# Half-height second products for the index scores, two heads side by side, and a fourth woven chunk in two groups

## The chip, the cores and the metric

The kernel runs on one core of a Trainium2 chip. The metric is the time of one execution on the device, in microseconds (us). Three timed runs of the kernel before gave 3226.47 to 3228.53 us, with a median of 3227.65. The engines are called TensorE (PE in the profile, its weight loads PEld), VectorE (DVE), ScalarE (ACT), GpSimd (POOL) and SyncE (SP, which issues most DMAs).

## The reference

One decoder block on an input x of 2048 tokens by 1024 features, all in float32. It has a projection into many parts, a convolution branch, a sparse attention branch, gates that mix the two, and a feed-forward part. What matters here is the "lightning indexer" that picks, for each query, the 256 keys that attention may use:

```python
q_idx = u_qi.reshape(B, L, N_HEADS, HEAD_DIM) * (D_IDX ** -0.5)      # 8 heads of 64
w_idx = u_wi * (H_IDX ** -0.5)
...
rel = jax.nn.relu(jnp.einsum('bqhd,bsd->bqhs', qib, k_idx))           # one block of 128 queries, all keys
score = jnp.einsum('bqh,bqhs->bqs', wb, rel).astype(jnp.float32)
score = jnp.where(causal[None], score, -jnp.inf)
_, idx = lax.top_k(score, topk)                                       # topk = 256
...
x = x + (jax.nn.silu(hf @ w_ffn_gate[layer]) * (hf @ w_ffn_up[layer])) @ w_ffn_down[layer]
```

All eight heads share one index key k_idx of 64 features. The last line is the feed-forward part, from which chunks are woven into the index stage.

## The kernel before, in words

**Stages.** The 2048 tokens are worked in four groups (g = 0 to 3) of 512 tokens, that is of four blocks of 128 queries. The list `ORDER` has the phases in order: A(0), C(0), then for each further group A(g), F(g-1), C(g), and F(3) at the end. A is the projection and the convolution branch, C is attention and the mixing, F is the feed-forward part. Each engine runs through this list with its own program; semaphores tie the engines together.

**Chunks.** Weights come in chunks of 1024 columns by 128 partitions. A product in near-float32 accuracy is made of three products in the chip's faster format fp32r: each operand is split into a high part and a low part, and high x high, low x high and high x low are added in PSUM (the low x low product is left out). So a chunk is 8 x 3 = 24 matmuls of 512 columns, in `col_chunk`, or step by step in `chunk_step`. The first time that a chunk is used it is "fresh": the raw weights land in RAW, ScalarE writes the high part (`hi`, L856), POOL the low part (`lo`, L621), and SyncE keeps both in DRAM. In later groups the split weights are loaded from there (L502). The chunks of F(0) are fresh; those of F(1) and F(2) are not.

**Index scores.** The index scores of a group are the last thing in phase A for groups 1 to 3; in group 0 they stand nearer to its beginning. The work is cut into units: one head of one query block against up to 512 keys (`units(b)`). Block b has (b + 1) x 128 keys; blocks 0 and 1 need no scores. Groups 0 to 3 have 16, 64, 96 and 128 units. The order is block, head, unit.

- QI holds per head the high part of the query in partitions 0 to 63 and the low part in 64 to 127. IH holds the key's high part twice (rows 0 to 63 and 64 to 127), IL the low part twice. One product with IH (L2129) and one with IL (L2130), each of 128 rows, make a unit's scores in one PSUM bank; the second adds the full query times the key's low part.
- ScalarE (`index_relus`, L1000) applies relu from the bank into one of four slots of TMP. It waits for the unit's second product, and for VectorE to have added the unit four before.
- VectorE (`index_rows`) multiplies by the head's weight and adds to the block's score row: L1536 for head 0, L1540 for the others, one unit after another.
- `idx_bank` gives the bank: six banks in turn for the first units, four later. `six_banks(g)` is the unit at which this changes; before, it is 67 in group 3. A unit's first product waits until the relu of the unit that had the bank before is done (`idx_held`).

**Weaving.** Between the units of groups 1 to 3 TensorE runs steps of the first chunks of the next F phase (L2024): `WOVEN` says how many chunks (3, 3 and 4 for groups 1, 2 and 3), and `woven_steps(g, n)` how many steps follow unit n. None stand before unit 4, and the last unit is followed by the 10 that are left. The third and fourth chunk use two of the six banks. After the last unit TensorE goes on with the rest of F (L2014 to L2016).

**What waits behind the sums.** In phase F, ScalarE first waits for all sums of the index scores (it needs TMP), then makes silu of the first gate chunk (L1240) and a copy of the first up chunk (L1248), and only then the high part of the fifth chunk of F(0). POOL multiplies the two (L775) and after that makes the fifth chunk's low part. VectorE's work after the sums is the search for each query's threshold.

The functions that the change touches:

## Time and profile before

| | |
|---|---|
| median of three timed runs | 3227.65 us |
| the profiled execution's own time | 3230.13 us |
| its span, from first to last instruction | 3228.3 us |
| mean granted clock of TensorE | 0.991 |
| TensorE busy | 3149.7 us, 98% |
| VectorE busy | 2001.1 us, 62% |
| ScalarE busy | 1312.5 us, 41% |
| GpSimd busy | 841.6 us, 26% |
| index stages on TensorE, groups 1, 2, 3 | 42.7, 57.0 and 77.5 us |

A matmul's duration reaches from its start to the modelled end of its results and overlaps the next one's, so the distance between two starts, not the duration, is what a matmul costs. The profile's "busy" counts any moment with at least one matmul under way. A weight load (PEld) is a separate instruction that comes before each matmul and mostly lies under the previous one. The granted clock is 1.0 at 2.4 GHz and 0.5 at 1.2 GHz.

### The profile page before, as it was taken

What the parts mean: (1) busy time and instruction counts of PE and PEld (TensorE: products, weight loads), DVE (VectorE), ACT (ScalarE), POOL (GpSimd) and SP (SyncE); (2) the same over time, 40 slices, a digit from 0 to 9 for tenths busy, and PEclk for the clock granted to TensorE, in tenths of its full rate; (3) what the DMA queues carried; (4) which work ended last, traced back from release to release, by engine and by line L of the source; (5) the groups of instructions that cost most, each with busy time, mean ns of one, the idle gap of its engine ahead of it and who ended that gap; (6) DMA issues with size and microseconds to landing.
All of it is one profiled execution on the core that took longest, in us unless ns stands there. A gap on an engine that the chain in (4) does not pass through costs nothing.

```text
span 3228.3 us, 41934 instructions
## 1 busy us (share of the span) xinstructions
PE 3149.7 (98%) x15075; PEld 2625.6 (81%) x15075; DVE 2001.1 (62%) x3438; ACT 1312.5 (41%) x2194; POOL 841.6 (26%) x732
## 2 busy tenths in 40 slices
PE   8998999999999999999999999999999999999998
PEld 7876788888888888888887888888888888888887
DVE  6987258688808447699995862769767688510001
ACT  4546421633337431351112854128676168420112
POOL 3642200166675000011313520000212325111213
PEclk9998999999999999999999999999999999999999
DMA  7984856699893656535555046553555510445554
GB/s 235 301 271 160 294 187 209 215 293 290 289 297 115 242 208 212 218 144 195 192 190 185 14 181 224 208 196 118 213 192 195 202 66 21 178 169 195 196 195 176
DMA packets 178673, 635.98 MB, mean 197 GB/s; under 512 B 11373, under 2 KB 96921, under 8 KB 116920
## 3 DMA queue, kind: packets, MB, share of 16 engines
q1 hardware_dynamic: 164160, 583.05, 52.1%
q10 hardware_dynamic: 14328, 50.42, 4.0%
q8 instruction: 121, 1.98, 0.2%
q14 instruction: 64, 0.52, 0.1%
HBM read 474.04 MB, written 159.38 MB: 196 GB/s over the span
## 4 chain that ended last, share of the span: by engine, by line
PE 81%; ACT 4%; DVE 3%; issue 2%; DMA 1%; POOL 0%; ACTq 0%; SPq 0%; POOLq 0%; DVEq 0%
PE PS L2079 19%; PE PS L2014 15%; PE PS L2016 15%; PE PS L2015 15%; PE PS L2265 3%; PE PS L2037 2%; PE PS L2129 2%; PE PS L2038 2%; PE PS L2130 2%; PE PS L2039 2%; PE PS L2024 1%; PE PS L2287 1%; PE PS L2288 1%; ACT probs L1126 1%; DVE probs L1824 1%
## 5 line engine op out<-in xcount | busy, mean ns | idle before, releaser
L2079 PE MATMUL PS<-WS,HT 128*128 128x512 f32 x2088 | 480.6, 389 | 5.7 <-POOL WS L621 5.7
L2079 PEld LDWEIGHTS PS<-WS,HT 128*128 128x128 f32 x2088 | 391.8, 188 | 87.8 <-issue 6.5
L1557 DVE TENSOR_SCALAR_CACHE_REDUCE flags<-W,cand 128x640 uint8<-128x640 f32 (+9 forms) x272 | 372.6, 1370 | 35.7 <-DVE cand L1592 27.8
L2014 PE MATMUL PS<-HF,WS 128*128 128x512 f32 x1008 | 392.3, 389 | 1.1 <-POOL WS L621 1.0
L2016 PE MATMUL PS<-HF,WS 128*128 128x512 f32 x1008 | 392.1, 389 | 0.0
L2015 PE MATMUL PS<-HF,WS 128*128 128x512 f32 x1008 | 392.1, 389 | 0.0
L621 POOL TENSOR_TENSOR WS<-RAW,WS 128x1024 fp32r<-128x1024 f32 x116 | 279.4, 2408 | 325.4 <-ACT WS L856 312.5
L775 POOL TENSOR_TENSOR TMP<-TMP 128x512 f32<-128x512 f32 x88 | 116.9, 1328 | 795.6 <-ACT TMP L1248 795.4
L2014 PE MATMUL PS<-HT,WS 128*128 128x512 f32 x816 | 321.0, 393 | 0.3 <-DVE HT L1372 0.3
L2016 PE MATMUL PS<-HT,WS 128*128 128x512 f32 x816 | 317.8, 389 | 0.0
L2015 PE MATMUL PS<-HT,WS 128*128 128x512 f32 x816 | 317.5, 389 | 0.0
L856 ACT ACTIVATE WS<-RAW 128x1024 fp32r<-128x1024 f32 x114 | 120.7, 1059 | 323.9 <-PE PS L2016 116.3
L2014 PEld LDWEIGHTS PS<-HF,WS 128*128 128x128 f32 x1008 | 189.2, 188 | 40.9 <-issue 1.7
L2016 PEld LDWEIGHTS PS<-HF,WS 128*128 128x128 f32 x1008 | 189.2, 188 | 39.3
L2015 PEld LDWEIGHTS PS<-HF,WS 128*128 128x128 f32 x1008 | 189.2, 188 | 39.2
L1917 DVE TENSOR_TENSOR XR<-PS,XR 128x1024 f32<-128x1024 f32 (+1 forms) x5 | 5.0, 1010 | 348.4 <-PE PS L2079 348.4
L1455 DVE SCALAR_TENSOR_TENSOR PS<-W,cw,PS 128x512 f32<-128x512 f32 x320 | 211.3, 748 | 0.0
L2265 PE MATMUL PS<-ident,probs 128*128 128x128 f32 x1088 | 179.5, 283 | 14.7 <-ACT probs L1126 10.0
L2079 PE MATMUL PS<-W,HT 128*128 128x512 f32 x792 | 185.7, 389 | 0.0
L1000 ACT ACTIVATE TMP<-PS 128x512 f32<-128x512 f32 (+3 forms) x304 | 155.5, 546 | 69.0 <-PE PS L2130 48.0
L2014 PEld LDWEIGHTS PS<-HT,WS 128*128 128x128 f32 x816 | 153.2, 188 | 33.4 <-issue 1.8
L2015 PEld LDWEIGHTS PS<-HT,WS 128*128 128x128 f32 x816 | 153.3, 188 | 32.2 <-issue 1.0
(318 smaller groups left out, 6499.1 us busy)
## 6 DMA issues: line engine op xcount, KB each, us to landing
WS<-split_weights_scratch SPq DMA_DIRECT2D x234, 1024.0 KB, 4.8
split_weights_scratch<-WS SPq DMA_DIRECT2D x116, 1024.0 KB, 5.0
W<-split_weights_scratch SPq DMA_DIRECT2D x114, 1024.0 KB, 4.8
RAW<-in_w_in SPq DMA_DIRECT2D x34, 512.0 KB, 6.0
RAW<-in_w_ffn_gate SPq DMA_DIRECT2D x22, 512.0 KB, 6.3
RAW<-in_w_ffn_up SPq DMA_DIRECT2D x22, 512.0 KB, 6.4
RAW<-in_w_ffn_down SPq DMA_DIRECT2D x22, 512.0 KB, 5.7
gate_b_scratch<-TMP ACTq DMA_DIRECT2D x32, 256.0 KB, 5.2
```

Source lines behind the costliest of these rows:

```text
L621: nc.gpsimd.tensor_tensor(out=WS[:, slot, 1, :], in0=RAW[:, slot, :], in1=WS[:, slot, 0, :].bitcast(f32), op=ALU.subtract).then_inc(w_lo, 1)
L775: nc.gpsimd.tensor_tensor(out=TMP[:, s, :], in0=TMP[:, s, :], in1=TMP[:, 2 + s, :], op=ALU.mult).then_inc(h_prod, 1)
L856: nc.scalar.activation(WS[:, slot, 0, :], RAW[:, slot, :], ACT.Copy).then_inc(w_hi, 1)
L1000: nc.scalar.activation(TMP[:, idx_done % 4, 0:w], PS[:, idx_bank(g, n), 0:w], ACT.Relu, scale=DH ** -0.5).then_inc(idx_relu, 1)
L1455: nc.vector.scalar_tensor_tensor(out=TAPSUM[:, c, :], in0=GLU[:, c, ds(k0 + i, ROWS)], scalar=cw[:, c, ds(k0 + i, 1)], in1=TAPSUM[:, c, :] ...
L1557: step(nc.vector.tensor_scalar(flags[:, 0:n], keys(g, t, 0, n), cand[:, t:t + 1].bitcast(f32), 0.0, op, ALU.add, accum_out=count[:, t:t + 1]))
L2014: mm(PS[:, bank, :], wh, src[:, 0, k, :], start=k == 0, stop=False)
L2015: mm(PS[:, bank, :], wh, src[:, 1, k, :], start=False, stop=False)
L2016: ins = mm(PS[:, bank, :], wl, src[:, 0, k, :], start=False, stop=k == KD - 1)
L2037: mm(o, split(c, 0)[:, at], src(0, k), start=k == 0, stop=False)
L2079: ins = mm(PS[:, 2 * t + half, :], lhs, split(c, w_part)[:, half * 512:(half + 1) * 512], start=first and part == 0 and w_part == 0, stop= ...
L2265: ins = nc.tensor.transpose(PS[:, 4 + k % 2, (2 * a + e) * P:(2 * a + e + 1) * P], prob(g, i, e)[:, (k0 + a) * P:(k0 + a + 1) * P], ident[ ...
```

## The change

Three things change.

1. **Half-height second products.** For odd heads, QI now holds the high part in partitions 64 to 127 and the low part in 0 to 63. The second product uses only the 64 rows with the query's high part: rows 0 to 63 for an even head, 64 to 127 for an odd one. The product of the two low parts, which the 128-row product had contained, is left out. The products of an even and an odd head use different halves of the array and different banks and are issued one behind the other.
2. **Batches.** The units come in a new order: for each pair of heads and each two pieces of 512 keys, a batch of four units (two heads by two pieces), or of two where one piece is left. TensorE does all first products of a batch, then the second ones in pairs, then the woven steps of its units. Group 0 has eight batches of two, group 1 sixteen of four, group 2 sixteen of four and sixteen of two, group 3 thirty-two of four. ScalarE's waits follow: relu 1 and 2 of a batch of four wait for the third second product. `six_banks` is rounded down to a multiple of 12: it is 24, 48 and 60 for groups 1, 2 and 3.
3. **Weaving.** Groups 1 and 2 weave four chunks (96 steps) instead of three (72).

```diff
--- before.py
+++ after.py
@@ -133,12 +133,12 @@
 
         return max((m for m in range(n) if idx_bank(g, m) == idx_bank(g, n)), default=-1)
 
-    WOVEN = (0, 3, 3, 4)
+    WOVEN = (0, 4, 4, 4)
 
     def six_banks(g):
 
         second = next(n for n in range(IDX_UNITS[g]) if 2 * 3 * KD in woven_steps(g, n))
-        return second - 3
+        return (second - 3) // 12 * 12
 
     def woven_bank(g, q):
 
@@ -198,6 +198,13 @@
 
         n = (b + 1) * P
         return [(s, min(512, n - s)) for s in range(0, n, 512)]
+
+    def idx_batches(b):
+
+        us = units(b)
+        for pair in range(HEADS // 2):
+            for u in range(0, len(us), 2):
+                yield [(2 * pair + e, s, w) for e in range(2) for s, w in us[u:u + 2]]
 
     IDX_UNITS = [sum(HEADS * len(units(b)) for b in blocks(g) if picks(b)) for g in range(GROUPS)]
     BITS = 31
@@ -965,7 +972,8 @@
                         for e in range(2):
                             h = 2 * (j % 4) + e
                             scale = 2.0 ** (h + 1) * DH ** -0.5 if j < 4 else 1.0
-                            nc.scalar.activation(dst[0:DH, h, :], PS[DH * e:DH * e + DH, q_bank(g, j), :], ACT.Copy,
+                            at = DH * e if j >= 4 else 0
+                            nc.scalar.activation(dst[at:at + DH, h, :], PS[DH * e:DH * e + DH, q_bank(g, j), :], ACT.Copy,
                                                  scale=scale).then_inc(q_hi, 1)
                         hi(c + 2, c % 2)
                         side_products(c - c0)
@@ -991,10 +999,11 @@
                         for b in blocks(g):
                             if not picks(b):
                                 continue
-                            for h in range(HEADS):
-                                for s, w in units(b):
+                            for batch in idx_batches(b):
+                                first = idx_done
+                                for m, (h, s, w) in enumerate(batch):
                                     n = idx_done - start
-                                    act.wait_ge(idx_psum, idx_done + 1)
+                                    act.wait_ge(idx_psum, first + (1 if m == 0 else len(batch) - 1 if m < len(batch) - 1 else len(batch)))
                                     if idx_done >= 4:
                                         act.wait_ge(idx_sum, idx_done - 3)
                                     nc.scalar.activation(TMP[:, idx_done % 4, 0:w], PS[:, idx_bank(g, n), 0:w],
@@ -1498,8 +1507,10 @@
                             h = 2 * (j % 4) + e
                             scale = 2.0 ** (h + 1) * DH ** -0.5 if j < 4 else 1.0
                             dve.wait_ge(q_hi, q_hi_at(g, j, e))
-                            ins = nc.vector.scalar_tensor_tensor(out=dst[DH:2 * DH, h, :], in0=PS[DH * e:DH * e + DH, q_bank(g, j), :],
-                                                                 scalar=scale, in1=dst[0:DH, h, :].bitcast(f32), op0=ALU.mult,
+                            at = DH * e if j >= 4 else 0
+                            ins = nc.vector.scalar_tensor_tensor(out=dst[DH - at:2 * DH - at, h, :],
+                                                                 in0=PS[DH * e:DH * e + DH, q_bank(g, j), :], scalar=scale,
+                                                                 in1=dst[at:at + DH, h, :].bitcast(f32), op0=ALU.mult,
                                                                  op1=ALU.subtract)
                         ins.then_inc(q_free, 1)
 
@@ -1527,20 +1538,21 @@
                                 chained(nc.vector.memset(keys(g, t, 0, n), 0.0))
                                 chained(nc.vector.tensor_scalar(keys(g, t, n - P, P), upper[:, :], 0.0, None, ALU.is_lt))
                                 continue
-                            nu = len(units(b))
-                            for h in range(HEADS):
-                                for u, (s, w) in enumerate(units(b)):
+                            added = {}
+                            for batch in idx_batches(b):
+                                for h, s, w in batch:
                                     dve.wait_ge(idx_relu, idx_done + 1)
                                     src = TMP[:, idx_done % 4, 0:w]
                                     if h == 0:
                                         nc.vector.tensor_scalar(keys(g, t, s, w), src, wi[:, t, h:h + 1], None,
                                                                 ALU.mult).then_inc(idx_sum, 1)
                                     else:
-                                        dve.wait_ge(idx_sum, idx_done - nu + 1)
+                                        dve.wait_ge(idx_sum, added[s])
                                         nc.vector.scalar_tensor_tensor(out=keys(g, t, s, w), in0=src, scalar=wi[:, t, h:h + 1],
                                                                        in1=keys(g, t, s, w), op0=ALU.mult,
                                                                        op1=ALU.add).then_inc(idx_sum, 1)
                                     idx_done += 1
+                                    added[s] = idx_done
                             dve.wait_ge(idx_sum, idx_done)
                             chained(nc.vector.tensor_tensor(out=keys(g, t, n - P, P), in0=keys(g, t, n - P, P), in1=upper[:, :], op=ALU.add))
                             if split_counts(g):
@@ -2113,9 +2125,10 @@
                         for t, b in enumerate(blocks(g)):
                             if not picks(b):
                                 continue
-                            for h in range(HEADS):
-                                for s, w in units(b):
-                                    n = idx_done - start
+                            for batch in idx_batches(b):
+                                first = idx_done - start
+                                for m, (h, s, w) in enumerate(batch):
+                                    n = first + m
                                     if g == 0 and n < 3:
                                         pe.wait_ge(q_free, 4 + 1 + 2 + n)
                                     if g == 0 and n == 3:
@@ -2125,12 +2138,19 @@
                                     held = idx_held(g, n)
                                     if held >= 0:
                                         pe.wait_ge(idx_relu, start + held + 1)
-                                    o, lhs = PS[:, idx_bank(g, n), 0:w], QI[:, h, t * P:(t + 1) * P]
-                                    mm(o, lhs, IH[:, s:s + w], start=True, stop=False)
-                                    mm(o, lhs, IL[:, s:s + w], start=False, stop=True).then_inc(idx_psum, 1)
-                                    idx_done += 1
+                                    mm(PS[:, idx_bank(g, n), 0:w], QI[:, h, t * P:(t + 1) * P], IH[:, s:s + w], start=True, stop=False)
+
+                                half = len(batch) // 2
+                                for u in range(half):
+                                    for e in range(2):
+                                        h, s, w = batch[u + half * e]
+                                        rows = slice(DH * e, DH * e + DH)
+                                        mm(PS[:, idx_bank(g, first + u + half * e), 0:w], QI[rows, h, t * P:(t + 1) * P],
+                                           IL[rows, s:s + w], start=False, stop=True).then_inc(idx_psum, 1)
+                                idx_done += len(batch)
+                                for n in range(first, first + len(batch)):
                                     if g > 0:
-                                        first = BASE["F", g - 1]
+                                        chunk0 = BASE["F", g - 1]
                                         for i in woven_steps(g, n):
                                             if i == 0 and h_done:
                                                 pe.wait_ge(sg_done, h_done)
@@ -2138,7 +2158,7 @@
                                                 pe.wait_ge(up_done, h_done)
                                             elif i == 2 * 3 * KD:
                                                 pe.wait_ge(idx_relu, start + six_banks(g))
-                                            chunk_step(first + i // (3 * KD), woven_bank(g, i // (3 * KD)), HF, i % (3 * KD))
+                                            chunk_step(chunk0 + i // (3 * KD), woven_bank(g, i // (3 * KD)), HF, i % (3 * KD))
                                     if g == 0:
                                         for i in early_steps(n):
                                             chunk_step(place_in(0, 0), conv_bank(0, 0), HT, i)
```

## Rows read from the trace of the kernel before

**Rows 1.** The page: busy us, share of the span, instructions of each engine.

```profile
PE 3149.7 (98%) x15075; PEld 2625.6 (81%) x15075; DVE 2001.1 (62%) x3438; ACT 1312.5 (41%) x2194; POOL 841.6 (26%) x732
```

**Rows 2.** Stretches: length, busy us of PE, PEld, DVE, ACT, POOL; PEclk, DMA share.

```profile
1360.20:1416.30 56.10, 56.07 (x260) 45.52 (x260) 55.75 (x99) 50.27 (x96) 0.00 (x0) 1.00 0.33 126
2186.60:2263.40 76.80, 75.92 (x349) 62.23 (x348) 76.37 (x133) 67.95 (x128) 0.00 (x0) 1.00 0.29 106
...
598.40:641.10 42.70, 41.91 (x201) 34.83 (x200) 39.23 (x66) 33.39 (x68) 7.37 (x3) 1.00 0.59 201
1357.70:1414.70 57.00, 56.97 (x265) 46.30 (x264) 54.84 (x98) 49.87 (x97) 0.00 (x0) 1.00 0.31 122
2184.10:2261.60 77.50, 76.62 (x353) 62.84 (x352) 75.27 (x132) 67.40 (x129) 0.00 (x0) 1.00 0.28 105
```

**Rows 3.** Timeline, group 3's last units: start, duration, instruction, [idle before, releaser].

```profile
2254.72 2.07 DVE L1540 SCALAR_TENSOR_TENSOR W<-TMP,wi,W 128x512 f32<-128x512 f32 x3
...
2254.89 1.93 ACT L1000 ACTIVATE TMP<-PS 128x512 f32<-128x512 f32 x3
2255.06 0.39 PE L2129 MATMUL PS<-IH,QI 128*128 128x512 f32 x1
2255.06 0.19 PEld L2130 LDWEIGHTS PS<-IL,QI 128*128 128x128 f32 x1
...
2255.54 0.19 PEld L2129 LDWEIGHTS PS<-IH,QI 128*128 128x128 f32 x1 [0.29 <-ACT TMP L1000]
2255.54 0.50 PE L2129 MATMUL PS<-IH,QI 128*128 128x512 f32 x1
```

**Rows 4.** Timeline of TensorE in group 3, around units of 128 and 384 columns, and the last steps.

```profile
2201.62 0.39 PE L2024 MATMUL PS<-HF,WS 128*128 128x512 f32 x1
...
2202.31 0.39 PE L2130 MATMUL PS<-IL,QI 128*128 128x512 f32 x1
...
2232.16 0.33 PE L2129 MATMUL PS<-IH,QI 128*128 128x384 f32 x1
2232.33 0.34 PE L2130 MATMUL PS<-IL,QI 128*128 128x384 f32 x1
...
2259.49 2.43 PE L2024 MATMUL PS<-HF,WS 128*128 128x512 f32 x10
```

**Rows 5.** Timeline near the start: from 128 rows to 44 and to 31.

```profile
14.10 0.42 PE L1992 MATMUL PS<-YS,W 128*128 128x128 f32 x1
14.45 0.28 PE L1978 MATMUL PS<-ident,W 44*128 44x44 f32 x1
...
14.45 0.16 PEld L1978 LDWEIGHTS PS<-ident,W 44*128 44x128 f32 x1 [0.22 <-issue]
14.66 0.14 PEld L1980 LDWEIGHTS PS<-ident,W 31*128 31x128 f32 x1
```

**Rows 6.** Group 0: its first products and VectorE's additions, first and last start.

```profile
L2129 PE MATMUL PS<-IH,QI x16: 334/389/497, 46.7 to 59.4; 128*128 128x384 f32 x8, 128*128 128x512 f32 x8
...
L1540 DVE SCALAR_TENSOR_TENSOR probs<-TMP,wi,probs x14: 617/684/2844, 52.5 to 65.6; 128x384 f32<-128x384 f32 x7, 128x512 f32<-128x512 f32 x7
```

**Rows 7.** Timeline around the end of group 1's index stage, by engine.

```profile
629.39 1.05 ACT L856 ACTIVATE WS<-RAW 128x1024 fp32r<-128x1024 f32 x1
...
642.70 0.60 ACT L1240 ACTIVATE TMP<-PS 128x512 f32<-128x512 f32 x1 [0.69 <-DVE W L1540]
...
645.18 2.40 POOL L621 TENSOR_TENSOR WS<-RAW,WS 128x1024 fp32r<-128x1024 f32 x1
...
641.13 0.39 PE L2014 MATMUL PS<-HF,WS 128*128 128x512 f32 x1
...
647.73 0.47 PE L2014 MATMUL PS<-HF,WS 128*128 128x512 f32 x1 [0.99 <-POOL WS L621]
```

**Rows 8.** A stretch, columns as in rows 2, at the start of group 2's attention.

```profile
1761.00:1764.00 3.00, 1.70 (x7) 1.27 (x7) 1.77 (x7) 2.56 (x6) 2.12 (x7) 0.69 0.83 280
```

**Rows 9.** Timeline of ScalarE: the first two relus of group 3.

```profile
2185.99 1.09 ACT L1000 ACTIVATE TMP<-PS 128x512 f32<-128x512 f32 x2 [21.07 <-PE PS L2130]
```

## Prediction

> **What bounds the kernel now.** I read the page's busy times first [rows 1]: TensorE works 98% of the span, so fewer TensorE cycles look like a plain saving. The table of stretches for the index stages says otherwise [rows 2]. From a group's first sum to its last, VectorE works 55.8 of 56.1 us in group 2 and 76.4 of 76.8 in group 3, and TensorE's busy time is as full in the same stretches. Both engines are loaded, and VectorE, which adds one unit after another, sets the pace. The timeline near the end of group 3's stage gives that pace: three additions of 512 columns take 2.07 us, the last of them 0.75, so they start (2.07 - 0.75) / 2 = 0.66 us apart, and TensorE's load for a unit's first product sits idle 0.29 us until a relu has freed the bank [rows 3]. TensorE can't run ahead: it has six banks at first and four later, ScalarE has four TMP slots.
>
> **What the change could save.** Ten matmuls of 512 columns take 2.43 us, the last of them 0.39, so they start (2.43 - 0.39) / 9 = 0.227 us apart; those of 384 0.17, of 256 half of 0.227; two of 128 between two of 512 take 0.69 - 2 x 0.227 = 0.236, so 0.118 each [rows 4]. Group 1 has 40 units of 512 and 8 each of 384, 256 and 128: one set of products costs 40 x 0.227 + 8 x (0.171 + 0.114 + 0.118) = 12.3 us; group 2 (72 units of 512) 19.6; group 3 (104) 26.8. Two sets and the woven steps (72, 72, 96 at 0.227) make 40.9, 55.4 and 75.4 us in stretches of 42.7, 57.0 and 77.5 [rows 2]. Were pairs to run side by side for nothing, half a set would go: 6, 10 and 13 us.
>
> **The price of changing rows.** Each batch goes from 128 rows to 64 and back. The trace has one such place, at the start: the last full transpose starts at 14.10 and takes 0.42 us, and the weight load for 44 rows starts only at 14.45; that matmul takes 0.28, and the load for 31 rows comes at 14.66 [rows 5]. Both times the load waits until 0.07 us before the previous matmul's end; elsewhere it starts together with that matmul (2255.06) and is hidden. An exposed load puts its own matmul off by 0.11 us (duration 0.50 against 0.39 [rows 3]); for 64 rows I take half, 0.055. Behind a 512-column matmul the next load thus starts 0.39 - 0.07 = 0.32 us after it. The Trainium skill has the same in TensorEngine Tiling, "Key Properties": changing the tiling mode drains the engine. The trace agrees, with those 0.35 and 0.21 us.
>
> A batch of four units of 512, in us from its last full product: first half-height load at 0.317, its matmul at 0.372, its neighbour at 0.43, the second pair at 0.60 and 0.655, the next full load at 0.655 + 0.317 = 0.97, its matmul at 1.08. Before, four second products put that matmul at 5 x 0.227 = 1.135. So the batch saves 0.055 us, not 0.45. With two units of 384 or 128 in it the same count gives 0.97 against 0.97 and 0.85 against 0.81: nothing. A batch of two units of 512 takes 0.317 + 0.055 + 0.055 + 0.317 + 0.108 = 0.85 against 0.68, a loss of 0.17; for 384, 256 and 128 the losses are 0.23, 0.29 and 0.28. So one change of rows costs about 0.2 us; bounds: 0 (no drain at half height) and 0.35 (the halves also wait for each other).
> By the Trainium skill's TensorE: Matmul & The Clock Gate, "Measured speedup vs the span model", a packed tile costs about 4 ns more than one alone. By that rule each batch would take another 0.05 us less, some 4 us of TensorE's work over the 88 batches; no half-height pair is in this trace to show it.
>
> **Group 0** (eight batches of two). TensorE loses 4 x 0.17 + 4 x 0.23 = 1.6 us. But its products start by 59.4 at the latest, and VectorE's last addition starts at 65.6 [rows 6], and what follows waits for those sums. I take 0; bounds 0 and 1.6.
>
> **Group 1** (16 batches of 512 and x, 24 more steps). TensorE: 40.9 + 24 x 0.227 = 46.3 us, batches about even, and 1 us because ScalarE's weight copy of 1.05 us [rows 7] now stands between relus that a whole batch needs. So the stage that begins at 598.4 ends at 645.7. VectorE is fed more slowly than it adds. The last pair starts 15 woven steps (3.4) and 0.7 us earlier, at 641.6; relu 0.43 later, first sum 0.65 after that, four sums of 0.66: the last sum ends at 645.4 instead of 642.7. What waits for that sum decides. Before: ScalarE's silu starts at 642.70, a product on POOL follows, then POOL splits the weights of the fifth chunk from 645.18 on, and TensorE starts that chunk at 647.73, 5.06 us after the last sum [rows 7]. The fourth chunk, from 641.13 on (24 x 0.227 = 5.4 us), covered this. Woven in, it covers nothing: TensorE starts at 645.4 + 5.06 = 650.4 instead of 647.7. That is a loss of 2.7 us, and the weaving only moves the hole. The hole of 4.7 us may also cost clock: a stretch in which TensorE was busy 1.7 of 3.0 us had a granted clock of 0.69 on average [rows 8], partly 1.2 GHz in place of 2.4. I take 3.3 us at half clock, 1.6 lost; bounds 0 (none falls) and 3.2 (twice as long). Group 1: +4.3.
>
> **Group 2** (16 batches of four, 16 of two, 24 more steps). 55.4 + 5.4 - 16 x 0.055 + 4 x (0.17 + 0.23 + 0.29 + 0.28) = 63.8 us, and in the half with four banks about 0.1 us of hole in each of 8 turns: 64.6. Before, the stage and the chunk behind it took 57.0 + 5.4 = 62.4. VectorE's 56 us no longer bind. These weights come from DRAM already split, so no POOL work stands behind the sums; the DMA share of 0.31 [rows 2] leaves room for one load more. Group 2: +2.2.
>
> **Group 3** (32 batches of four, steps as before). TensorE has less than VectorE's 77 us to do, so nothing but a little lead can be won. With six banks a batch waits only for the previous batch's first two relus. With four banks (units 60 to 127, 17 batches) its last first product waits for the last relu. That ring: load 0.05 us after the relu's end, exposed product up to the drained load 0.50 - 0.07 = 0.43, half-height product to its end 0.44, semaphore 0.04 [rows 3]: 0.96. Then relus: two take 1.09 us, one 0.60 alone, so they start 0.49 apart [rows 9]; three such steps and a last one of 0.60. Together 3.0 us, where VectorE needs 4 x 0.66 = 2.65. For batches with x = 384 it is 2.7 against 2.4. VectorE starves some 0.36 us in each of 17 batches, 6.1 us, less about 1 us of slack in the TMP slots. Group 3: +5. Bounds: 0 if changing rows is cheap, +13 if it is dear. The search that VectorE starts later is not waited for until attention.
>
> ScalarE's new waits (the second relu of a batch needs the third product) end 0.23 us after the first relu's and lie under its 0.49. The odd heads' swapped halves in QI cost nothing: as many copies of the same shape.
>
> **Sum**: 0 + 4.3 + 2.2 + 5 = +11.5 us. On the profiled execution's 3230.13 us (span 3228.3) that is 3241.6; it stood 2.5 us above the median of the timed runs, 3227.65, on which it is 3239, 0.35% slower.
>
> **Rivals.**
> (a) Changing rows costs next to nothing. For it: only small transposes show the drain. TensorE gets faster, but VectorE stays full: group 1 wins at most 0.5 (its release hangs on the last sum), group 3 at most 1 of lead, group 2 the moved chunk, 5.4, since 51 us of TensorE's work with it still fit under VectorE's 56. 3227.65 - 7 = 3221. With the price p, group 2's TensorE work is 51.2 + 64p; it is under 56 for p below 0.08 us, and that is where this case begins. It is the one on the other side.
> (b) The price is as I say, but the bursts are absorbed: the relus keep VectorE fed and the clock stays up. Group 3 loses 0 to 2, group 1 2 to 3, group 2 0 to 2: 3229 to 3234.
> (c) The halves do not overlap, so the change doesn't do what it says. Against the count above each pair then takes 0.17 more and each change as much as before; all 88 batches together cost some 30 us of TensorE's time, and group 3's ring grows to 3.4 us. Groups 1 to 3: about +8, +12, +12: 3258 to 3261.
>
> **Chances**: my case (+5 to +18) 0.52; (a) 0.17; (b) 0.16; (c) and prices above mine 0.15. Less than 0.2% (6.5 us) can't be told from no change. Faster by more: the better half of (a), and what I have not seen, 0.13; within: the rest of (a), (b) and the lowest part of mine, 0.29; slower 0.58. Range: from (a) to just short of (c), 3220 to 3257.
>
> **What would show it.** From a batch's last full product to its first half-height load: 0.32 us (no drain would show 0.23 or less). Starts of a pair's halves: under 0.1 us apart, 0.23 if (c). Behind the woven chunks of group 1 TensorE waits about 4.7 us for POOL. VectorE in group 3 takes 81 us from first to last sum, with a hole per batch from unit 60 on; in group 2 about 63, with holes throughout. I am wrong if VectorE's stretch in group 3 stays at 77 us, or TensorE's stage in group 2 is under 60.

## The result and the profile after

The changed kernel takes 3255.51 us (median of 4 runs, 3253.06 to 3256.90) against 3227.74 us for the kernel before: ratio 1.0087, 95% interval 1.0075 to 1.0099, so 27.8 us slower. The prediction was 3239 us in a range of 3220 to 3257: the direction and the range held, the size did not (11.5 us forecast, 27.8 measured). The range held because it was drawn to just short of case (c); 27.8 us lies beyond the 18 of my own case, and no case of the prediction gave this time. The profiled execution has a span of 3255.1 us against 3228.3.

First the page's busy line of the changed kernel (busy us, share of the span, instructions), which answers to [rows 1].

```profile
PE 3171.4 (97%) x15075; PEld 2596.8 (80%) x15075; DVE 2005.0 (62%) x3438; ACT 1300.6 (40%) x2194; POOL 842.9 (26%) x732
```

The number of instructions is the same on every engine. TensorE is busy 22 us longer and fills a smaller share of the span. The totals don't say where; stretches do. Here are those of the changed kernel (columns as in [rows 2]): group 1 from its first product to its last sum, groups 2 and 3 from the first sum to the last, three short stretches around the end of group 1's sums and in its second batch that matter below, and group 3's part with six banks and most of its part with four.

```profile
601.10:654.60 53.50, 51.35 (x224) 34.83 (x223) 40.82 (x68) 32.54 (x68) 7.11 (x3) 0.94 0.50 171
...
1375.30:1438.20 62.90, 62.90 (x277) 39.79 (x277) 58.21 (x99) 45.00 (x96) 0.00 (x0) 1.00 0.35 129
2203.80:2289.70 85.90, 85.54 (x344) 48.02 (x345) 77.94 (x133) 62.84 (x128) 0.00 (x0) 1.00 0.26 97
...
604.30:611.10 6.80, 6.54 (x18) 4.82 (x19) 3.68 (x8) 2.46 (x8) 0.57 (x1) 0.50 1.08 422
654.60:659.50 4.90, 0.45 (x2) 0.02 (x1) 4.66 (x11) 4.58 (x7) 3.64 (x3) 0.94 0.74 316
658.90:665.70 6.80, 6.10 (x14) 4.79 (x15) 6.43 (x9) 0.33 (x1) 5.36 (x4) 0.50 0.83 254
...
2203.80:2236.20 32.40, 32.40 (x153) 21.00 (x153) 30.78 (x57) 26.27 (x57) 0.00 (x0) 1.00 0.44 173
2236.20:2286.20 50.00, 49.64 (x179) 24.35 (x178) 43.99 (x73) 33.26 (x67) 0.00 (x0) 1.00 0.13 43
```

Group 2's sums took 56.1 us before and take 62.9, group 3's 76.8 before and 85.9. VectorE, which was busy all but 0.4 us of both [rows 2], is now idle 4.7 and 8.0 us of them. TensorE looks full in the same rows, yet it is no longer ahead of anybody: in group 3's late part (2236.2 to 2286.2) it is busy 49.64 of 50 us while its weight loads fill only 24 us and VectorE works 44. Before, the same part looked like this (20 us of it):

```profile
2236.20:2256.20 20.00, 20.00 (x89) 15.86 (x87) 19.84 (x35) 17.85 (x32) 0.00 (x0) 1.00 0.15 53
```

A TensorE record includes the time in which a matmul drains or waits for an exposed load, so this row is read by VectorE's column.

The start of each stage gives the loss by group. The first products start at 598.4, 1357.7 and 2184.1 before [rows 2] and at these times after (the view by line: count, shortest/median/longest in ns, first and last start):

```profile
L2141 PE MATMUL PS<-IH,QI x64: 221/389/796, 601.1 to 650.3; 128*128 128x512 f32 x40, 128*128 128x128 f32 x8, 128*128 128x256 f32 x8, 128*128 128x384 f32 x8
...
L2141 PE MATMUL PS<-IH,QI x96: 220/389/503, 1372.8 to 1434.7; 128*128 128x512 f32 x72, 128*128 128x128 f32 x8, 128*128 128x256 f32 x8, 128*128 128x384 f32 x8
...
L2141 PE MATMUL PS<-IH,QI x128: 220/399/505, 2201.3 to 2285.4; 128*128 128x512 f32 x104, 128*128 128x128 f32 x8, 128*128 128x256 f32 x8, 128*128 128x384 f32 x8
```

The delay is 2.7, then 15.1, then 17.2 us, and 26.8 at the end of the span. So group 0 loses 2.7 us (forecast 0), group 1 12.4 (4.3), group 2 2.1 (2.2) and group 3 9.6 (5).

**One change of rows and back** (timeline of the changed kernel, TensorE's matmuls and loads; it answers to [rows 5]):

```profile
2229.42 0.61 PE L2141 MATMUL PS<-IH,QI 128*128 128x512 f32 x2
...
2229.97 0.30 PEld L2148 LDWEIGHTS PS<-IL,QI 64*128 64x128 f32 x4 [0.35 <-issue]
2229.97 0.74 PE L2148 MATMUL PS<-IL,QI 64*128 64x512 f32 x4
2230.63 0.30 PEld L2036 LDWEIGHTS PS<-HF,WS 128*128 128x128 f32 x2 [0.37 <-issue]
2230.64 0.50 PE L2036 MATMUL PS<-HF,WS 128*128 128x512 f32 x1
```

The batch's last full product starts at 2229.65 (2229.42 + 0.61 less its own 0.39, but for rounding) and the half-height load at 2229.97: 0.32 us, as forecast. Four half-height products end 0.74 us after the first one's start: the halves of a pair start 0.003 us apart (2229.968 and 2229.971 in the trace), the second pair 0.335 behind the first, and the next full load 0.33 behind that. From last full product to the next full load it is 0.986 us; the forecast was 0.97. Two terms of that count were off, and they nearly cancel. The load at half height, left exposed, makes its matmul 0.50 us long instead of 0.39, thus 0.11 us, as much as an exposed load of 128 rows, where I had taken half. And the second product of a pair starts 0.003 us behind the first, where I had taken 0.055. The Trainium skill's TensorE: Matmul & The Clock Gate, "LDWEIGHTS (loading the stationary operand)", has a load's time follow its columns and not its rows; the trace agrees, with matmuls of 0.50 us behind an exposed load of 64 rows and of 128.

**Group 3's ring**, four banks (timeline of the changed kernel around 2273):

```profile
2271.59 2.74 DVE L1551 SCALAR_TENSOR_TENSOR W<-TMP,wi,W 128x512 f32<-128x512 f32 x4 [0.68 <-ACT TMP L1009]
...
2273.08 0.49 PE L2141 MATMUL PS<-IH,QI 128*128 128x512 f32 x1
...
2273.50 0.73 PE L2148 MATMUL PS<-IL,QI 64*128 64x512 f32 x4
2274.04 0.60 ACT L1009 ACTIVATE TMP<-PS 128x512 f32<-128x512 f32 x1 [1.01 <-PE PS L2148]
...
2274.67 1.41 DVE L1551 SCALAR_TENSOR_TENSOR W<-TMP,wi,W 128x512 f32<-128x512 f32 x2 [0.34 <-ACT TMP L1009]
```

Read it as a circle: the exposed last first product at 2273.08, the drained pair at 2273.50, ScalarE's relu at 2274.04 after 1.01 us without work, VectorE's next addition at 2274.67. VectorE's four additions took 2.74 us and it then waited 0.34: a period of 3.08 us. The forecast was 3.0 for the ring (its terms add up to 3.03) and 2.65 for VectorE's part. What the ring has more is 0.54 us from pair to relu where 0.48 was taken (the exposed load again). VectorE's 0.09 more is the end of its last addition, which in a chain without holes lies under the next.

**Group 1**, two places (timelines of TensorE, ScalarE and POOL of the changed kernel; the second place answers to [rows 7]):

```profile
602.27 0.56 PE L2141 MATMUL PS<-IH,QI 128*128 128x512 f32 x2
...
602.51 1.30 ACTq L1105 DMA_DIRECT2D q_scratch<-QS  x1
603.91 1.25 ACT L1009 ACTIVATE TMP<-PS 128x512 f32<-128x512 f32 x3 [1.45 <-issue]
...
604.56 0.90 PE L2141 MATMUL PS<-IH,QI 128*128 128x512 f32 x2 [1.73 <-ACT TMP L1009]
605.39 0.90 PE L2148 MATMUL PS<-IL,QI 64*128 64x512 f32 x4
606.22 4.63 PE L2036 MATMUL PS<-HF,WS 128*128 128x512 f32 x10
...
654.63 0.60 ACT L1249 ACTIVATE TMP<-PS 128x512 f32<-128x512 f32 x1
...
657.10 2.36 POOL L628 TENSOR_TENSOR WS<-RAW,WS 128x1024 fp32r<-128x1024 f32 x1
...
659.60 0.77 PE L2026 MATMUL PS<-HF,WS 128*128 128x512 f32 x1 [4.56 <-POOL WS L628]
```

The second place is the forecast one: the last sum ends at 654.60, silu, a product and POOL's split follow, and the fifth chunk starts 5.00 us later (forecast 5.06), after a hole of 4.56 us (forecast 4.7). The clock is at 0.50 for 6.8 us from 658.9 on, TensorE works in 6.10 us of them, and so about 3.1 us are lost; I had taken 1.6.

The first place I had not seen. The second batch has two first products that fit into free banks (602.27) and a third that must wait for the relu of unit 0. ScalarE issues a DMA of q_scratch for 1.30 us just then, so that relu starts only at 603.91 and TensorE stands idle 1.73 us. Then ten woven steps take 4.63 us where they take 2.43 at full clock [rows 4]: the granted clock is 0.50 from 604.3 to 611.1. The kernel before has the same issue and the same late relu; it was covered, because six woven steps (from 600.19 to 601.71) stood ahead of that wait:

```profile
599.80 1.32 ACTq L1096 DMA_DIRECT2D q_scratch<-QS  x1
601.22 3.00 ACT L1000 ACTIVATE TMP<-PS 128x512 f32<-128x512 f32 x8 [1.46 <-PE PS L2130]
```

### The profile page after: what moved, and what is told of

It is laid out like the page before. It is cut to its first block, busy times and chain, and to the rows that moved or that the text cites. A ratio compares the mean times of both kernels' runs of the same rounds, so it can differ in the third digit from the quotient of the medians.

```text
span 3255.1 us, 41931 instructions
## 1 busy us (share of the span) xinstructions
PE 3171.4 (97%) x15075; PEld 2596.8 (80%) x15075; DVE 2005.0 (62%) x3438; ACT 1300.6 (40%) x2194; POOL 842.9 (26%) x732
## 4 chain that ended last, share of the span: by engine, by line
PE 80%; DVE 4%; ACT 4%; issue 3%; DMA 0%; POOL 0%; ACTq 0%; DVEq 0%; SPq 0%; POOLq 0%
PE PS L2091 19%; PE PS L2026 15%; PE PS L2028 15%; PE PS L2027 15%; PE PS L2285 3%; PE PS L2036 2%; PE PS L2141 2%; PE PS L2049 2%; PE PS L2050 2%; PE PS L2051 2%; PE PS L2307 1%; PE PS L2308 1%; ACT probs L1135 1%; DVE probs L1836 1%; PE PS L2148 1%
## 5 line engine op out<-in xcount | busy, mean ns | idle before, releaser
L1569 DVE TENSOR_SCALAR_CACHE_REDUCE flags<-W,cand 128x640 uint8<-128x640 f32 (+9 forms) x272 | 372.6, 1370 | 35.6 <-DVE cand L1604 27.8
L2026 PE MATMUL PS<-HF,WS 128*128 128x512 f32 x992 | 387.3, 390 | 4.7 <-POOL WS L628 4.6
L2027 PE MATMUL PS<-HF,WS 128*128 128x512 f32 x992 | 387.1, 390 | 0.0
L2028 PE MATMUL PS<-HF,WS 128*128 128x512 f32 x992 | 386.9, 390 | 0.0
L2026 PEld LDWEIGHTS PS<-HF,WS 128*128 128x128 f32 x992 | 186.9, 188 | 44.2 <-issue 5.3
L2028 PEld LDWEIGHTS PS<-HF,WS 128*128 128x128 f32 x992 | 186.9, 188 | 38.9
L2027 PEld LDWEIGHTS PS<-HF,WS 128*128 128x128 f32 x992 | 186.9, 188 | 38.8
L1009 ACT ACTIVATE TMP<-PS 128x512 f32<-128x512 f32 (+3 forms) x304 | 143.2, 550 | 108.1 <-PE PS L2148 97.3
L2028 PEld LDWEIGHTS PS<-HT,WS 128*128 128x128 f32 x816 | 153.2, 188 | 32.4
```

What stands on the lines that cost most here:

```text
L1009: nc.scalar.activation(TMP[:, idx_done % 4, 0:w], PS[:, idx_bank(g, n), 0:w], ACT.Relu, scale=DH ** -0.5).then_inc(idx_relu, 1)
L1569: step(nc.vector.tensor_scalar(flags[:, 0:n], keys(g, t, 0, n), cand[:, t:t + 1].bitcast(f32), 0.0, op, ALU.add, accum_out=count[:, t:t + 1]))
L2026: mm(PS[:, bank, :], wh, src[:, 0, k, :], start=k == 0, stop=False)
L2027: mm(PS[:, bank, :], wh, src[:, 1, k, :], start=False, stop=False)
L2028: ins = mm(PS[:, bank, :], wl, src[:, 0, k, :], start=False, stop=k == KD - 1)
```

## The experiments

| run | median us | kernel before | ratio (95%) | sums, groups 1, 2, 3 (us) |
|---|---|---|---|---|
| before | 3227.74 | | | 40.8, 56.2, 76.8 |
| after | 3255.51 | 3227.74 | 1.0087 (1.0075 to 1.0099) | 50.1, 62.9, 86.0 |
| after_full | 3244.28 | 3227.47 | 1.0058 (1.0044 to 1.0072) | 47.9, 59.9, 82.5 |
| after_three | 3249.19 | 3227.47 | 1.0070 (1.0056 to 1.0083) | 44.9, 60.0, 86.0 |
| before_four | 3231.61 | 3227.47 | 1.0012 (1.0003 to 1.0021) | 42.8, 58.3, 76.8 |
| after_early | 3249.67 | 3227.47 | 1.0073 (1.0059 to 1.0086) | 45.7, 62.9, 85.2 |
| after_relu_half | 3243.47 | 3226.16 | 1.0056 (1.0043 to 1.0070) | 48.7, 63.0, 77.9 |
| before_half_alone | 3343.67 | 3226.16 | 1.0365 (1.0346 to 1.0384) | 63.0, 91.4, 124.5 |
| after_same_half | 3271.36 | 3226.16 | 1.0139 (1.0123 to 1.0154) | 53.9, 71.2, 90.1 |
| after_two_full | 3250.56 | 3226.16 | 1.0074 (1.0061 to 1.0088) | 48.7, 60.4, 86.0 |
| mended | 3239.41 | 3226.32 | 1.0040 (1.0026 to 1.0053) | 43.5, 60.4, 85.2 |
| before_034 | 3225.20 | 3226.32 | 0.9995 (0.9986 to 1.0004) | 40.8, 58.3, 76.8 |

The last column is the time from a group's first addition to the end of its last in the profiled execution. The kernel before was timed again beside each set of runs, and its median moved by up to 1.6 us; so every difference below is taken from the kernel before in the same row. The ratio isn't the quotient of the two medians, from which it differs by up to 0.0006. An interval reaches 3 to 6 us to each side, and a difference between two of the runs is uncertain by some 6; a smaller difference told below rests on the traces. The theory tested: the loss has three parts of their own, the fourth chunk woven in, the order in batches (banks and relus come in bursts), and the rows changed twice a batch. The rivals: changing rows costs all of it; or the clock does.

**after_full**: batches and fourth chunk stay, the second products use all 128 rows.

```diff
-mm(PS[...], QI[rows, h, t * P:(t + 1) * P], IL[rows, s:s + w], start=False, stop=True)
+mm(PS[...], QI[:, h, t * P:(t + 1) * P], IL[:, s:s + w], start=False, stop=True)
```

> The changed kernel with its batches, waits and weaving, but the second products at full height (128 rows), so no change of rows. My theory (the halves overlap, two changes of rows take back what that saves, and the time goes into bursts and holes): about 8 us faster than the changed kernel, 3247 us. Group 3's ring gets 0.2 us shorter in 17 batches, group 2's batches of two get back 4 us, the holes of group 1 stay. Rival 1 (changing rows is the whole loss): 3228 to 3235. Rival 2 (half height still saves TensorE's time): slower than the changed kernel, 3265 and more.

Measured 3244.28 us: without any change of rows the kernel is still 16.8 us slower than before. The half-height products cost the other 11.0. In group 3:

```profile
2192.40:2274.90 82.50, 82.27 (x343) 60.76 (x344) 77.97 (x133) 63.00 (x128) 0.00 (x0) 1.00 0.27 99
```

VectorE is idle 4.5 of 82.5 us in an order whose TensorE work is that of before (it also has six banks to unit 60 only, in place of 67): of the 9.2 us that group 3's sums grew, the batch order made 5.7 and the change of rows 3.5.

**before_four** and **after_three**: the fourth chunk alone, put in and taken out.

```diff
-    WOVEN = (0, 3, 3, 4)   # before
+    WOVEN = (0, 4, 4, 4)   # before_four; after_three is the reverse, in the changed kernel
```

> The kernel before with the fourth woven chunk in groups 1 and 2 alone. My theory: in group 1 the hole in front of the fifth chunk opens (3 us) with perhaps a half-clock stretch (3 us), in group 2 about 1.5 us are won because VectorE's pace left TensorE holes: 3230 to 3233. Rival (weaving fills TensorE's holes and helps): 3222 to 3226.

> The changed kernel, but with three woven chunks in groups 1 and 2 as before. My theory: the hole of 4.6 us in front of the fifth chunk of F(0) shrinks to about 1 and the half-clock stretch behind it goes (3.4 us); group 2 stays as it is, since TensorE sets its pace now. 3248 us. Rival (the fourth chunk costs nothing or helps): 3255 or slower.

Measured 3231.61 (4.1 us above the kernel before) and 3249.19 (21.7 above it, 6.1 less than the change costs). TensorE's timeline in before_four has the forecast hole, and the window that begins in it the clock:

```profile
644.71 2.20 PE L2024 MATMUL PS<-HF,WS 128*128 128x512 f32 x9
...
651.55 0.77 PE L2014 MATMUL PS<-HF,WS 128*128 128x512 f32 x1 [4.64 <-POOL WS L621]
```

```profile
648.90:655.70 6.80, 4.15 (x10) 3.32 (x11) 6.40 (x11) 2.27 (x4) 6.80 (x5) 0.50 0.88 311
```

From the first product of group 1 to its attention this kernel takes 4.4 us longer than before, which is the 4.3 us that I had forecast for the whole group; half of the 4.15 us worked in that window, 2.1 us, is the clock. In after_three there is no hole behind the sums. Its second batch has the other hole as well, 1.67 us at 604.7, but no fall of the clock:

```profile
604.00:611.00 7.00, 6.33 (x34) 4.69 (x34) 5.16 (x11) 4.28 (x12) 1.06 (x1) 1.00 1.06 410
```

So a hole of 1.7 us cost only its own length here and 3.3 us of clock more in the changed kernel (half of the 6.54 us worked at 0.50). What decides between the two is not shown by these runs. Each kernel was profiled in one execution, so it may as well differ from execution to execution as from kernel to kernel.

**after_early**: the six woven steps of unit 4 stand right behind that unit's first product, ahead of the wait, as they did before.

```diff
                                     mm(PS[...], QI[...], IH[:, s:s + w], start=True, stop=False)
+                                    if g > 0 and n == 4:
+                                        for i in woven_steps(g, n):
+                                            ...
+                                            chunk_step(BASE["F", g - 1], woven_bank(g, 0), HF, i)
```

> The changed kernel, but the six woven steps of unit 4 run right behind unit 4's first product, as before, and not behind the whole second batch. My theory: they cover the wait of unit 6 for the first relu, the hole of 1.7 us in group 1 goes and with it the half-clock stretch (3.4 us), groups 2 and 3 win up to 1 us each: 3249 us. Rival (that hole only moves to another wait): 3254 to 3256.

Measured 3249.67, 22.2 us above the kernel before and thus 5.6 less than the change costs. The timeline and the window of the place:

```profile
601.31 0.50 PE L2141 MATMUL PS<-IH,QI 128*128 128x512 f32 x1
601.65 1.55 PE L2036 MATMUL PS<-HF,WS 128*128 128x512 f32 x6
603.65 0.56 PE L2141 MATMUL PS<-IH,QI 128*128 128x512 f32 x2 [0.40 <-ACT TMP L1009]
```

```profile
603.00:610.00 7.00, 6.60 (x36) 4.73 (x35) 5.56 (x13) 4.92 (x14) 0.95 (x1) 1.00 1.07 413
```

The hole went from 1.73 to 0.40 us, the clock stays at 1.00, and group 1's sums shrank by 4.4 us: 1.3 of hole and, by the two windows, some 3 of clock. This is the mechanism that the prediction missed, and moving six woven steps undoes it.

**after_relu_half**: in group 3 ScalarE's relu works on half of a unit's columns, the other half of TMP is added as it lies. This shortens ScalarE's part of the ring; TensorE and VectorE do all that they did.

```diff
+                                    w = w // 2 if g == 3 else w
                                     nc.scalar.activation(TMP[:, idx_done % 4, 0:w], PS[:, idx_bank(g, n), 0:w],
```

> The changed kernel, but in group 3 ScalarE applies relu only to the first half of a unit's columns (it leaves the rest of TMP as it was; TensorE and VectorE do all they did). My theory: the ring of relus is the bound of the four-bank stretch; with relus of about 0.25 us between starts the ring falls from 3.08 to 2.3 us, VectorE's 2.65 binds again, its stretch in group 3 falls from 86 to 78 us, the kernel to 3246. Rival (TensorE's row changes bind there): 86 us stay, 3255.

Measured 3243.47, 17.3 us above the kernel before and thus 10.5 less than the change costs, with every change of rows still in it. Group 3's sums make 8.1 of that; 1.4 are in group 1's sums, which the edit doesn't touch and which had a shorter stretch at half clock in this execution. The windows of group 3's sums and of their late part, and VectorE's timeline in it:

```profile
2199.60:2277.50 77.90, 77.29 (x346) 48.19 (x347) 76.27 (x134) 41.98 (x129) 0.00 (x0) 1.00 0.28 105
...
2235.00:2275.00 40.00, 39.68 (x171) 23.58 (x171) 39.77 (x68) 20.69 (x65) 0.00 (x0) 1.00 0.15 54
...
2264.77 7.38 DVE L1552 SCALAR_TENSOR_TENSOR W<-TMP,wi,W 128x512 f32<-128x512 f32 x11
```

VectorE is busy 39.77 of 40 us, and eleven additions follow each other without a hole. The rows are changed as often and the sums are back at 77.9 us, 1.1 above before: a change of rows costs group 3 next to nothing by TensorE's time, only by its place in a circle that runs through four banks and four relus.

**before_half_alone**: the order of before, each second product at half height by itself, so that every unit changes rows twice and no two halves are neighbours. (QI's odd heads are swapped as in the change; the cut leaves those lines out.)

```diff
-mm(o, lhs, IL[:, s:s + w], start=False, stop=True).then_inc(idx_psum, 1)
+rows = slice(DH * (h % 2), DH * (h % 2) + DH)
+mm(o, QI[rows, h, t * P:(t + 1) * P], IL[rows, s:s + w], start=False, stop=True).then_inc(idx_psum, 1)
```

> The kernel before in its order, without batches, but each second product on its own at half height, so that every unit changes rows twice and no pair overlaps. It measures the price. My theory (0.32 us from the full product to the half-height load, 0.11 exposed, the same back): a unit of 512 takes 0.85 us in place of 0.45, 0.4 us for each of 304 units less what VectorE's pace hides in groups 2 and 3: 3330 to 3350. Rival (a change costs 0.08 or less): under 3275.

Measured 3343.67, 117.5 us slower than before. The timeline of one unit:

```profile
2320.34 0.40 PE L2131 MATMUL PS<-IH,QI 128*128 128x512 f32 x1
2320.67 0.50 PE L2133 MATMUL PS<-IL,QI 64*128 64x512 f32 x1
2321.10 0.50 PE L2026 MATMUL PS<-HF,W 128*128 128x512 f32 x1
2321.43 0.40 PE L2131 MATMUL PS<-IH,QI 128*128 128x512 f32 x1
```

Into half height 0.33 us, out of it 0.43, and the full product that comes next is held up by its own exposed load, so that the one behind it starts 0.33 later in place of 0.227. Three products take 1.09 us from start to start where three full ones take 3 x 0.227 = 0.68: this is the price by itself, 0.41 us for the two changes of a lone 512-column product. For 304 units that would be 125 us, so VectorE's pace hides little of it. A batch of four spreads nearly the same over four products and gets two of them under their neighbours, which is why it comes out even.

**after_same_half**: both heads of a pair lie in, and use, rows 0 to 63, so the rows change as often but no two products can run side by side.

```diff
-at = DH * e if j >= 4 else 0
+at = 0
-rows = slice(DH * e, DH * e + DH)
+rows = slice(0, DH)
```

> The changed kernel, but both heads of a pair keep the high part in partitions 0 to 63, so the second products of a pair lie in the same half of the array and can't overlap. My theory (the overlap is real): a batch of four takes 0.45 us longer, one of two 0.23; group 3's ring 3.3 to 3.5 us, group 2 bound by TensorE: 14 to 22 us slower than the changed kernel, 3269 to 3277. Rival (the overlap is only in the records): 3255.

Measured 3271.36, 45.2 us above the kernel before and thus 17.4 more than the change costs. Timelines of a batch and, where four banks are in turn, of VectorE:

```profile
2266.74 1.12 PE L2141 MATMUL PS<-IH,QI 128*128 128x512 f32 x4
...
2267.79 1.19 PE L2148 MATMUL PS<-IL,QI 64*128 64x512 f32 x4
...
2293.07 2.74 DVE L1551 SCALAR_TENSOR_TENSOR W<-TMP,wi,W 128x512 f32<-128x512 f32 x4 [0.34 <-ACT TMP L1009]
```

Four second products take 1.19 us instead of 0.74, two distances of 0.227 more. The side-by-side pairs of the change are real, and rival (c) is out. One step of my expectation missed, though the total fell within it: the ring of group 3 was to grow to 3.3 to 3.5 us and is 3.08 still (2.74 + 0.34). The first relu needs only the first half-height product, which comes no later. The loss is where TensorE's time counts: 3.8, 8.3 and 4.1 us in the sums of groups 1, 2 and 3 (table), of group 3 in its part with six banks.

**after_two_full**: only batches of four change rows; those of two use 128.

```diff
-rows = slice(DH * e, DH * e + DH)
+rows = slice(DH * e, DH * e + DH) if half == 2 else slice(0, P)
```

> The changed kernel, but batches of two (all of group 0, half of group 2's) do their second products at full height; batches of four stay at half height. My theory: group 2 gains 16 x 0.2 = 3 us, group 0 up to 1.6: 3251. Rival (batches of two pay as the others do): 3255 or slower.

Measured 3250.56, 24.4 us above the kernel before and thus 3.4 less than the change costs, with group 3 as it was (86.0 us, it has no batch of two). Group 2's sums:

```profile
1371.40:1431.80 60.40, 60.30 (x278) 41.54 (x277) 57.71 (x99) 44.84 (x96) 0.00 (x0) 1.00 0.37 136
```

62.9 became 60.4: the 16 batches of two in group 2 cost 2.5 us, against the 3.9 of TensorE's time that I had counted for them. Nor are group 0's eight batches free, as I had said. The product that started 20.9 us after the group's first, just behind the index scores, starts 22.5 us after it in the changed kernel and 21.7 in the kernels of the new order whose batches of two are at full height: 0.8 us for the order and 0.8 for the rows.

**mended** and **before_034**: the first has both repairs and, of the two fourth chunks, only group 2's; the second is the kernel before with that chunk.

```diff
+    WOVEN = (0, 3, 4, 4)   # both; mended also has the edits of after_early and after_two_full
```

> The changed kernel with three repairs together: the early woven steps back behind unit 4's first product, batches of two at full height, and three woven chunks in group 1 (four in groups 2 and 3). My theory adds their gains: 4 + 4 + 5 = 13 us, 3242; what is left over the kernel before is the ring of group 3 (8 us) and the bursts of group 1 and 2. Rival (the repairs touch the same loss): 3246 to 3248.

> The kernel before with the fourth woven chunk in group 2 only, where the weights come already split and TensorE had holes under VectorE's pace. The one part of the change that the experiments leave standing: 1 us faster than before, 3226 to 3227, less than the measurement can tell. Rival (weaving more never pays): 3228 to 3231.

Measured 3239.41 and 3225.20. The first is 13.1 us above the kernel before, so the repairs give back 14.7 of the 27.8 us. Group 3's stretch in mended:

```profile
2184.40:2269.70 85.30, 84.93 (x344) 47.55 (x344) 78.14 (x133) 63.13 (x129) 0.00 (x0) 1.00 0.26 98
```

Its 85.3 us are 8.5 more than before, the largest part of what remains. before_034 can't be told from the kernel before (0.9986 to 1.0004). In its trace the sums take 58.4 us instead of 56.2 and the 5.4 us of the chunk behind are gone; TensorE is through with both 61.4 us after the group's first product where it was at 62.5. That is the 1 us expected, and less than the medians can tell:

```profile
1356.40:1414.80 58.40, 58.40 (x276) 49.08 (x275) 57.10 (x99) 50.20 (x97) 0.00 (x0) 1.00 0.38 137
```

None of these kernels is measurably faster than the one before. Not tried: six banks for the index scores to the end of group 3. The woven chunks hold two of them now; whether the ring would open without them is not shown.

## Why the prediction was right or wrong

**Right, as measured.** VectorE sets the pace and has nothing to gain from a faster TensorE. The drain (0.32 us) and the pairs side by side came out as worked, and a batch of four saves almost nothing, as forecast; its count (0.986 us to the next full load, forecast 0.97) is near by luck, as the load at half height was taken 0.055 us too short and the start of a pair's second half 0.05 too late. As worked came also the chain behind group 1's last sum (5.00 us, forecast 5.06) and its hole (4.56, forecast 4.7), and group 2's sums (62.9 us, forecast about 63). That group 2 as a whole lost 2.1 us, forecast 2.2, has some luck in it: its index stage and woven chunks took 65.3 us where 64.6 was forecast, and behind it the clock was at half for 6.8 us where it had been for 10.2, which gives back about 1 us.

**Wrong: the term of group 1**, +4.3, which measured 12.4. Its stage was to end 2.7 us late relative to its start and ended 9.2 late. I counted TensorE's work and the batches' prices, but took "batches about even" and did not follow the units' waits through the first batches, as I did for group 3's ring. The second batch then waits 1.73 us for a relu that ScalarE's DMA issue delays, and the clock stays at half for 6.8 us; after_early took 4.4 us off the sums by moving the woven steps alone. Nor did I count a clock for that place, and for the forecast hole I took 3.3 us of work at half clock where 6.10 were measured (1.4 us more lost). Some 5.8 of group 1's 8.1 us of error are in these two holes: 4.4 and 1.4. The remaining 2.3 us have no experiment of their own.

**Wrong in size: the term of group 3**, +5, which measured 9.6 (of it 9.2 in the sums). Per batch the period is 3.08 us against VectorE's 2.65: 0.43 instead of 0.36 lost, in 17 batches 7.3 instead of 6.1 us. Most of that difference is the load at half height, taken at 0.055 us and measured at 0.11. The 1 us of slack in the TMP slots did not appear, and the part with six banks, taken as free, has VectorE idle 1.6 of 32.4 us. The trace bears the sum out: the last 68 additions take 50.3 us where they took 42.9, 7.4 more, and those before them 1.8 more. The last 68 take 47.0 us in after_full, 42.7 in after_relu_half and 50.6 in after_same_half. after_full and after_relu_half show the ring to be the cause: without row changes 5.7 of the 9.2 us stay, and with short relus 1.1.

**Wrong: group 0**, at nothing and with 1.6 as its bound. It took 2.7. The step that failed is that what follows waits for the sums. They end no later (66.2 us, before 66.4), but TensorE's next work doesn't wait for them. This is its stretch behind them, in the kernel before:

```profile
70.00:100.00 30.00, 30.00 (x134) 24.82 (x134) 28.39 (x72) 8.72 (x11) 12.54 (x7) 1.00 0.94 300
```

TensorE has no hole there, so the 1.6 us of TensorE's own count pass on in full: 22.5 us in place of 20.9, as told at after_two_full. The other 1.1 us come later, ahead of attention, and lie within what these executions differ by: from the group's first product to attention the kernels whose group 0 is that of before took 198.5, 198.5 and 199.7 us.

**The rivals.** (a), changing rows for nothing, fell with before_half_alone, (c), no overlap, with after_same_half; (b), bursts absorbed, with the rings of group 3. The clock is a part and not the whole: the two stretches at 0.50 in group 1 cost 6.3 us of that group's 12.4, and group 3's sums ran at 1.00. By parts, from the medians: fourth chunk 4.1 us, batch order 12.7 (after_full less before_four), half height 11.0. By the intervals each of the last two is uncertain by some 6 us and the first by 3, so order and half height can't be ranked. The forecast had no term for the order by itself; it stood in group 3's ring and in 1 us of group 1, and it is the part that looks like no work at all.

## What to carry to other kernels

Products of half the rows that pair up save TensorE's time only when a run between two changes of rows is long: here four products of 512 columns save 0.04 us and two lose 0.17. Before regrouping, write down for each buffer in flight (bank, slot) the circle that frees it, unit by unit, from the very first batch: the four banks that kept VectorE full in an even stream left it a hole in every batch of four, and small work that used to stand in a wait must stay in it. And work taken from behind a wait to shorten another stretch uncovers that wait, with the clock's fall on top.

## What the runs showed of the hardware

- A change between 128 and 64 rows drains the array: 0.32 us from a 512-column product to the next load, and 0.11 us for the exposed load, in each direction; a lone half-height product with the full one ahead of it thus takes 0.87 us of the stream instead of 0.454. A batch of two of 512 columns in group 2 takes 0.75 us from the last full product to the next full load and 0.11 for that load, where three products took 0.68. The Trainium skill's TensorEngine Tiling, "Key Properties", has the drain; the trace agrees, with these 0.32 us.
- Products on rows 0 to 63 and 64 to 127 start 0.003 us apart and run side by side; on the same rows they follow at 0.23 us.
- The same hole costs differently in the profiled executions, of which each kernel has one. The one of 1.7 us in group 1's second batch was followed by 6.8 us at half clock in the changed kernel, by 3.4 us in after_full, after_relu_half and after_two_full, and by none in after_three. At the one behind the sums, 4.1 to 4.6 us, the clock fell for 6.8 us in five kernels and for 3.4 in two, mostly before TensorE was at work again. Half of what TensorE works in such a stretch is lost. The kernel before has stretches of both lengths too (990.8 to 997.6 and 1902.1 to 1905.5, both at 0.50).
- TensorE's busy share read 99% (49.64 of 50 us) in a stretch in which the batches wait for drains and relus; its matmul records are stretched by drained and exposed loads, and only VectorE's column and the period of a batch tell that the stretch is bound by a circle.
